# First phase of a hybrid decoder layer: GLU weights loaded as whole rows, later rows on the other queue, transposes of two tiles by transfers

## What was changed

`w_glu` comes as four blocks of two chunks (256 whole rows of 1024 columns), still on GpSimd's queue. In tile 0 the first two gate and two value groups are summed together, chunk by chunk, in four banks. Groups 4 to 7 follow groups 0 to 3 on SyncE's queue without a wait; groups 8 to 15 go behind `w_glu` on GpSimd's queue, with the convolution's first weights between and mask, mixing weights and biases after. Groups 8 to 15 are scaled into eight buffers where `w_uv` comes later, and SyncE transposes them by transfers straight into `hnT1`; `w_uv` waits for these. The halo rows move one tile later, and the order of the work on ScalarE and VectorE follows.

```diff
@@ -89,6 +89,10 @@
 
 class Ctx:
     pass
+
+
+def rows1(k, g):
+    return k.hs1[g % 2] if g < 4 else k.hs1w[(g - 4) % 8]
 
 
 def rows_landed(eng, k, n):
@@ -140,7 +144,7 @@
     k.ld_ident, k.ld_vec, k.ld_gb1, k.ld_bs, k.ld_bv = (load(n) for n in ("ident", "vec", "gb1", "bs", "bv"))
     k.ld_x = [load("x%d" % g) for g in range(NSUB)]
     k.ld_xh, k.ld_wst, k.ld_mask = load("xh"), load("wst"), load("mask")
-    k.ld_win = {n: load("win_" + n) for n in ("a0", "a1", "g0", "g1", "uv")}
+    k.ld_win = {n: load("win_" + n) for n in ("q0", "q1", "q2", "q3", "uv")}
     k.ld_tz = [load("tz%d" % i) for i in range(2)]
     k.ld_wout = load("wout")
     k.ld_wk, k.ld_wv, k.ld_wq, k.ld_wo = load("wk"), load("wv"), load("wq"), load("wo")
@@ -152,6 +156,7 @@
 
     k.tr_hs = [nc.alloc_semaphore("tr_hs%d" % i) for i in range(4)]
     k.tr_P = [nc.alloc_semaphore("tr_P%d" % i) for i in range(2)]
+    k.tr_x = [nc.alloc_semaphore("tr_x%d" % i) for i in range(8)]
 
 
     def flag(name):
@@ -218,7 +223,9 @@
     k.aTT = tile("aTT", R5, [128, 4, 65, 32], BF16)
     k.yT = tile("yT", R5, [128, 4, 65 * 32], BF16)
     k.junk1 = tile("junk1", R6, [128, D], BF16)
+
     k.hs1 = [tile("hs1_%d" % i, R6 + 2 * KB + 2 * KB * i, [128, D], BF16) for i in range(2)]
+    k.hs1w = [tile("hs1w%d" % i, R1 + 2 * KB * i, [128, D], BF16) for i in range(8)]
     k.gb1 = tile("gb1", R6 + 6 * KB, [128, D], F32)
     k.sig_t = [tile("sig%d" % i, R6 + 10 * KB + KB * i, [128, 512], BF16) for i in range(2)]
     k.a_t = [tile("a%d" % i, R6 + 12 * KB + KB * i, [128, 512], BF16) for i in range(2)]
@@ -294,20 +301,12 @@
     rows(2)
     rows(3)
     sp.dma_start(out=k.vec[:], in_=k.vec_d).then_inc(k.ld_vec, 16)
-
-    sp.wait_ge(k.ld_win["a0"], 16)
     for g in range(4, 8):
         rows(g)
-    sp.wait_ge(k.ld_win["a1"], 16)
-    for g in range(8, 12):
-        rows(g)
-    sp.dma_start(out=k.xhalo[0:32, :], in_=k.xh_d).then_inc(k.ld_xh, 16)
-    sp.dma_start(out=k.wst_f[:], in_=k.wst_d).then_inc(k.ld_wst, 16)
-    sp.dma_start(out=k.mask_f[:], in_=k.mask_d).then_inc(k.ld_mask, 16)
-    sp.dma_start(out=k.kc_t[:], in_=k.bs_d).then_inc(k.ld_bs, 16)
-    sp.dma_start(out=k.bv[:], in_=k.bv_d.partition_broadcast(128)).then_inc(k.ld_bv, 16)
-    for g in range(12, NSUB):
-        rows(g)
+
+    for g in range(8, NSUB):
+        sp.wait_ge(k.hs.sem, k.hs.count(0, g))
+        sp.dma_start_transpose(out=k.hnT1[:, :, g * 128:(g + 1) * 128], in_=rows1(k, g)[:]).then_inc(k.tr_x[g - 8], 16)
 
     for j in range(4):
         b, n = k.r1.find("mix", NT1 - 1, j)
@@ -391,13 +390,25 @@
 def pool_program(pool, k):
     w_in_v = k.w_in_d.rearrange("(k p) n -> p k n", p=128)
     pool.dma_start(out=k.identb[:], in_=k.ident_d).then_inc(k.ld_ident, 16)
-    for nm, src, dst in (("g0", 512, 512), ("a0", 0, 0), ("g1", 768, 768), ("a1", 256, 256)):
-        pool.dma_start(out=k.w_glu[:, :, dst:dst + 256], in_=w_in_v[:, :, src:src + 256]).then_inc(k.ld_win[nm], 16)
+
+    def rows(g):
+        pool.dma_start(out=k.h[:, g, :], in_=k.x_d[g * 128:(g + 1) * 128, :]).then_inc(k.ld_x[g], 16)
+
+
+    for i in range(4):
+        pool.dma_start(out=k.w_glu[:, 2 * i:2 * i + 2, :], in_=w_in_v[:, 2 * i:2 * i + 2, 0:D]).then_inc(k.ld_win["q%d" % i], 16)
+    for g in range(8, 12):
+        rows(g)
+    pool.dma_start(out=k.tc[:], in_=k.tz_d[:, 0:2]).then_inc(k.ld_tz[0], 16)
+    pool.dma_start(out=k.xhalo[0:32, :], in_=k.xh_d).then_inc(k.ld_xh, 16)
+    for g in range(12, NSUB):
+        rows(g)
+    pool.dma_start(out=k.wst_f[:], in_=k.wst_d).then_inc(k.ld_wst, 16)
+    pool.dma_start(out=k.mask_f[:], in_=k.mask_d).then_inc(k.ld_mask, 16)
+    pool.dma_start(out=k.kc_t[:], in_=k.bs_d).then_inc(k.ld_bs, 16)
+    pool.dma_start(out=k.bv[:], in_=k.bv_d.partition_broadcast(128)).then_inc(k.ld_bv, 16)
     pool.memset(k.tbd[0][:].rearrange("p r c t -> p (r c t)").bitcast(F32), 0.0).then_inc(k.zero.sem, k.zero.hit(0))
     pool.memset(k.ones_b[:], 1.0).then_inc(k.ones.sem, k.ones.hit())
-
-    pool.wait_ge(k.ld_win["a1"], 16)
-    pool.dma_start(out=k.tc[:], in_=k.tz_d[:, 0:2]).then_inc(k.ld_tz[0], 16)
     pool.wait_ge(k.ld_tz[0], 16)
     pool.wait_ge(k.zero.sem, k.zero.count(0))
     pool.wait_ge(k.ones.sem, k.ones.count())
@@ -412,6 +423,9 @@
     expand(pool, k, k.tbd_p, 1)
     pool.wait_ge(k.tbd_p.sem, k.tbd_p.count(1, 3))
     pool.dma_start(out=k.tc[:], in_=k.tz_d[:, 2:4]).then_inc(k.ld_tz[1], 16)
+
+    for i in range(8):
+        pool.wait_ge(k.tr_x[i], 16)
     pool.dma_start(out=k.w_uv[:], in_=w_in_v[:, :, 1024:2048]).then_inc(k.ld_win["uv"], 16)
 
 
@@ -509,18 +523,33 @@
     def A1(t, s):
         g = 4 * t + s
         pe.wait_ge(k.hs.sem, k.hs.count(0, g))
-        transposes(k.r1, ("A1", g), rows(k.hs1[g % 2]))
+        transposes(k.r1, ("A1", g), rows(rows1(k, g)))
 
     def hn1(q, t):
         return k.hnT1[:, q, 512 * t:512 * (t + 1)]
 
+    def glu_first():
+
+        four = []
+        for c in range(2):
+            for nm, c0 in (("g", 512), ("a", 0)):
+                b, n = k.r1.take("glu", 0, nm, c)
+                if n:
+                    pe.wait_ge(b.out, n)
+                four.append((b, c0 + c * 128))
+        for q in range(8):
+            if q % 2 == 0:
+                pe.wait_ge(k.ld_win["q%d" % (q // 2)], 16)
+            for b, c0 in four:
+                i = pe.matmul(b.f32(), lhsT=k.w_glu[:, q, c0:c0 + 128], rhs=hn1(q, 0), start=(q == 0), stop=(q == 7))
+                if q == 7:
+                    i.then_inc(b.full, 1)
+
     def glu_gate(t, c):
-        pe.wait_ge(k.ld_win["g%d" % (c // 2)], 16)
         b, n = k.r1.take("glu", t, "g", c)
         group(b, n, b.f32(), [(k.w_glu[:, q, 512 + c * 128:512 + (c + 1) * 128], hn1(q, t)) for q in range(8)])
 
     def glu_value(t, c):
-        pe.wait_ge(k.ld_win["a%d" % (c // 2)], 16)
         b, n = k.r1.take("glu", t, "a", c)
         group(b, n, b.f32(), [(k.w_glu[:, q, c * 128:(c + 1) * 128], hn1(q, t)) for q in range(8)])
 
@@ -541,23 +570,24 @@
         A1(0, s)
     for t in range(NT1):
         for s in range(4):
-            made(k.r1, "A1", 4 * t + s)
-        for c in range(4):
+            if t < 2:
+                made(k.r1, "A1", 4 * t + s)
+            else:
+                pe.wait_ge(k.tr_x[4 * t + s - 8], 16)
+        if t == 0:
+            glu_first()
+        for c in range(2 if t == 0 else 0, 4):
 
             glu_gate(t, c)
             if c == 3 and t == 0:
                 A1(1, 1)
-            elif c == 3 and t + 1 < NT1:
-                A1(t + 1, 3)
             glu_value(t, c)
             if t == 0 and c == 2:
                 A1(1, 0)
             elif t == 0 and c == 3:
                 A1(1, 2)
                 A1(1, 3)
-            elif t > 0 and t + 1 < NT1 and c < 3:
-                A1(t + 1, c)
-            if t == 1 and c == 2:
+            if t == 2 and c == 2:
                 pe.wait_ge(k.hs.sem, k.hs.count("halo"))
                 b, n = k.r1.take("halo")
                 if n:
@@ -567,9 +597,9 @@
                     i = pe.transpose(out=pv[:, q * 32:(q + 1) * 32], in_=k.hsh[0:32, q * 128:(q + 1) * 128],
                                      identity=k.identb[0:32, 0:32])
                 i.then_inc(b.full, 1)
-            if t == 2 and c == 0:
+            if t == 3 and c == 0:
                 halo()
-            if t == 2 and c == 1:
+            if t == 3 and c == 1:
 
                 pe.wait_ge(k.ones.sem, 1)
                 pe.wait_ge(k.wsT.sem, k.wsT.count())
@@ -833,21 +863,9 @@
         i.then_inc(k.rstd.sem, k.rstd.hit(key))
 
 
-    def stats1(t):
-        if t == 0:
-            half_stats1(0)
-            half_stats1(2)
-        else:
-            for s in range(4):
-                act.wait_ge(k.ld_x[4 * t + s], 16)
-                squares(0, 4 * t + s, k.junk1)
-            finish(0, 4 * t, 4 * t + 4)
-
-    def half_stats1(g):
-        for s in range(2):
-            act.wait_ge(k.ld_x[g + s], 16)
-            squares(0, g + s, k.junk1)
-        finish(0, g, g + 2)
+    def square1(g):
+        act.wait_ge(k.ld_x[g], 16)
+        squares(0, g, k.junk1)
 
     def sigmoid(t, c):
 
@@ -859,25 +877,43 @@
         i = act.activation(out=k.sig_t[c % 2][:], in_=b.f32(), func=AF.Sigmoid, bias=bias(4 + c))
         i.then_inc(b.out, 1)
 
-    stats1(0)
+    square1(0)
+    square1(1)
+    finish(0, 0, 2)
+    square1(2)
+    finish(0, 2, 3)
+    square1(3)
+    finish(0, 3, 4)
+    square1(4)
+    square1(5)
+    finish(0, 4, 6)
+    square1(6)
+
     act.wait_ge(k.ld_vec, 16)
-
     sigmoid(0, 0)
     sigmoid(0, 1)
-    half_stats1(4)
+    square1(7)
+    finish(0, 6, 8)
     sigmoid(0, 2)
-    half_stats1(6)
+    square1(8)
+    square1(9)
     sigmoid(0, 3)
-    stats1(2)
+    square1(10)
+    square1(11)
+    finish(0, 8, 12)
+    for c in range(4):
+        sigmoid(1, c)
+        square1(12 + c)
+    finish(0, 12, 16)
     act.wait_ge(k.ld_xh, 16)
     act.wait_ge(k.stat.sem, k.stat.n)
```

(66 more changed lines are left out.)

## What the kernel has to compute

```python
def rmsnorm(x, g):
    xf = x.astype(jnp.float32)
    y = xf * lax.rsqrt(jnp.mean(xf * xf, axis=-1, keepdims=True) + RMS_EPS)
    return (y * g.astype(jnp.float32)).astype(x.dtype)

def conformer_conv_group(za, zg, conv_w, conv_b, ln_g, ln_b):
    a = za * jax.nn.sigmoid(zg)
    a = causal_depthwise_conv(a, conv_w, conv_b)     # width 31, per channel
    return jax.nn.silu(layernorm(a, ln_g, ln_b))

# x (4, 4096, 1024) f32, w_in (1024, 2048): four blocks of 512 columns
hn = rmsnorm(h, norm_mix_g)
z = hn @ w_in + b_in
za, zg, zu, zv = jnp.split(z, [512, 1024, 1536], axis=-1)
conv_out = conformer_conv_group(za, zg, ...)
gm_out = gmlp_group(zu, zv, ...)
h = h + jnp.concatenate([conv_out, gm_out], axis=-1) @ w_out
h = h + cross_attention(rmsnorm(h, norm_xa_g), mn, ...)
h = h + swiglu(rmsnorm(h, norm_ffn_g), w_gate_up, w_down)
y = rmsnorm(h, final_norm_g)
```

## Where the time went without the edit

| | |
|---|---|
| time, median of 3 runs | 921.39 us (920.51 to 921.45) |
| the profiled execution | 919.6 us, span of its slowest core 918.3 us |
| spans of the eight cores | 909.4 to 918.3 us |
| TensorE (PE) busy | 826.4 us, 90% |
| VectorE (DVE), ScalarE (ACT), GpSimd (POOL) busy | 49%, 34%, 9% |
| TensorE busy, 0 to 110 us from the start | 74.0 us |
| granted clock, 50 to 80 us | 0.83 to 0.86 of full speed |
| PE idle for a transfer or a scaled row, in 0 to 150 us | 25.0 us before bank half psA's transposes, 3.0 us before psB's |

### Its profile

How to read it: one execution, slowest core, us unless ns; L and a number is a source line. 1 busy time by engine, 2 the same in 40 slices (tenths; PEclk the granted TensorE clock), 3 DMA queues, 4 the chain that set the end, 5 groups by cost and what they waited for, 6 DMA issues and landing times.

```text
span 918.3 us, 12628 instructions; the slowest of 8 cores (909.4 to 918.3 us)
## 1 busy us (share of the span) xinstructions
PE 826.4 (90%) x4182; PEld 404.9 (44%) x4256; DVE 446.4 (49%) x679; ACT 308.5 (34%) x589; POOL 80.6 (9%) x72
## 2 busy tenths in 40 slices
PE   1768999969999899999589999999999999999991
PEld 1334594434448344443234444444444444444440
DVE  2457555778673576775235323332333333344544
ACT  2653135556765444443011111111111111125662
POOL 3035003235100000001000000100001000000000
PEclk9989959989999999999889999999999999999996
DMA  9871614004999844356932000280000900001122
GB/s 176 197 231 28 112 17 77 1 1 61 188 180 175 143 79 83 70 104 87 183 74 47 1 1 1 39 134 0 1 1 2 158 14 1 1 24 69 70 92 115
DMA packets 79150, 69.68 MB, mean 76 GB/s; under 512 B 52048, under 2 KB 64336, under 8 KB 78832
## 3 DMA queue, kind: packets, MB, share of 16 engines
q0 software_dynamic: 22032, 34.11, 24.1%
q1 hardware_dynamic: 57056, 34.76, 15.7%
HBM read 82.01 MB, written 8.39 MB: 98 GB/s over the span
## 4 chain that ended last, share of the span: by engine, by line
PE 74%; DMA 7%; DVE 6%; issue 5%; ACT 4%; SPq 3%; POOL 1%; DVEq 0%; ACTq 0%; POOLq 0%
PE psB L489 36%; PE psA L489 32%; DMA sb_w_glu<-w_in 3%; SPq L331 3%; DMA sb_h<-x 2%; ACT sb_junk L815 1%; DMA sb_hnT<-sb_hs 1%; PE psA L702 1%; DVE sb_h L1323 1%; PE psB L601 1%; PE psA L601 1%; PE psB L600 1%; PE psA L600 1%; PE psB L702 1%; DMA sb_PT<-sb_P 1%
## 5 line engine op out<-in xcount | busy, mean ns | idle before, releaser
L1323 DVE TENSOR_TENSOR sb_h<-psB,sb_h 128x512 f32<-128x512 f32 x113 | 76.9, 690 | 60.9 <-PE psB L489 60.4
L815 ACT ACTIVATE sb_junk<-sb_h 128x1024 bf16<-128x1024 f32 x64 | 67.5, 1055 | 79.4 <-DVE sb_h L1323 64.8
L489 PE MATMUL psB<-sb_hnT,sb_wg 128*128 128x512 bf16 x335 | 81.5, 383 | 14.0 <-DMA sb_hnT<-sb_hs 13.3
L1065 ACT ACTIVATE sb_sg<-psB 128x512 f32<-128x512 f32 x43 | 25.7, 597 | 183.7 <-PE psB L489 183.6
L489 PE MATMUL psB<-sb_wd,sb_hmid 128*128 128x512 bf16 x349 | 84.3, 379 | 1.4 <-DVE sb_hmid L1454 1.1
L489 PE MATMUL psA<-sb_hnT,sb_wg 128*128 128x512 bf16 x354 | 84.4, 379 | 0.3
L1454 DVE TENSOR_TENSOR sb_hmid<-psB,sb_sg 128x512 bf16<-128x512 f32 x44 | 30.4, 692 | 110.2 <-PE psB L489 109.1
L1065 ACT ACTIVATE sb_sg<-psA 128x512 f32<-128x512 f32 x45 | 26.9, 597 | 167.4 <-PE psA L489 163.4
L489 PE MATMUL psA<-sb_hnT,sb_wu 128*128 128x512 bf16 x347 | 82.6, 379 | 0.2
L489 PE MATMUL psB<-sb_hnT,sb_wu 128*128 128x512 bf16 x346 | 82.3, 379 | 0.4
L489 PE MATMUL psA<-sb_wd,sb_hmid 128*128 128x512 bf16 x338 | 81.9, 379 | 0.5
(11 more groups left out here) (161 smaller groups left out, 1060.1 us busy)
## 6 DMA issues: line engine op xcount, KB each, us to landing
sb_h<-x SPq DMA_DIRECT2D x16, 512.0 KB, 11.2
out<-sb_yb SPq DMA_DIRECT2D x16, 512.0 KB, 2.7
sb_wg<-ffn_w_gate_up POOLq DMA_DIRECT2D x2, 1536.0 KB, 16.9
sb_wu<-ffn_w_gate_up POOLq DMA_DIRECT2D x2, 1536.0 KB, 25.9
sb_wd<-ffn_w_down POOLq DMA_DIRECT2D x2, 1536.0 KB, 33.9
sb_wg<-ffn_w_gate_up POOLq DMA_DIRECT2D x2, 1280.0 KB, 13.4
sb_wu<-ffn_w_gate_up POOLq DMA_DIRECT2D x2, 1280.0 KB, 21.0
sb_wd<-ffn_w_down POOLq DMA_DIRECT2D x2, 1280.0 KB, 26.4
```

The costliest lines, as they stand in the source:

```text
L489: i = pe.matmul(out, lhsT=l, rhs=r, start=(j == 0), stop=(j == m - 1))
L815: i = act.activation(out=junk[:], in_=k.h[:, g, :], func=AF.Square, accum_out=k.stat_t[:, si, g:g + 1])
L1065: act.activation(out=k.sgb[m % 2][:], in_=b.f32(), func=AF.Silu).then_inc(b.out, 1)
L1323: i = dve.tensor_tensor(out=k.h[:, g, hf * 512:(hf + 1) * 512], in0=b.f32(), in1=k.h[:, g, hf * 512:(hf + 1) * 512], op=ALU.add)
```

## Timing with the edit

New time over old: 0.9851, so faster.

| | before | after |
|---|---|---|
| median time | 921.39 us (5 runs, 920.51 to 921.6) | 907.32 us (4 runs, 906.81 to 908.18) |
| ratio, 95% interval | | 0.9851 (0.9839 to 0.9864), faster by 1.5% |
| profiled execution | 919.6 us | 906.81 us |
| span of its slowest core | 918.3 us (core 2) | 905.8 us (core 7) |
| convolution's first matmul, that core | 110.56 us | 96.56 us |

One further run of after took 1051.06 us with one die at a clock of 0.80; it is not in the comparison.

What follows compares the result with a forecast made beforehand. The prediction held that late weights and rows, not TensorE, pace the first projection until 110.56 us. Its terms sum to 92, 94 with a late start; 16 to 17 us saved should reach the end: 905 us, range 898 to 914.

Steps and rivals of the forecast that it cites:

- the convolution at 94 us: End of the first projection on TensorE: terms summing to 92 us, 94 with a late start, against 110.56 before.
- letting rows 4 to 7 land beside the weights, and the small loads behind the last rows: Loads in the first projection: x 8 to 11 land near 42 us, the last rows near 55 instead of 61.
- weights complete near 33 us, tile 0 at 41: Start of the first projection: w_glu and eight row groups complete near 33 us, not 40 or later; tile 0 ends near 41.
- summing chunks as they land helps tile 0: Tile 0 of the first projection: summing chunks as they land lets it end near 41 us.
- 14.1 us for a transpose by transfer: Transposes for tiles 2 and 3: each transfer taken to land in 14.1 us, as measured beside weight loads.
- The stall before tile 2: Between tiles 1 and 2: transposes land near 60 us, tile 1 ends at 56, so TensorE stalls about 4 us.
- The rival of eight queued transposes at 940 us: Transposes queue at about 14 us each among loads, tile 2 starts after 100, near 940 us; slower given 0.06.
- The sum: First projection: 26 start, 15 tile 0, 15 tile 1, 4 stall, 14 and 14 tiles 2 and 3, 4 rest: 92 us.
- their issue, forecast near 48 us: Tile 2's transposes by transfer: issued near 48 us, landing near 60.
- the stretch from tile 2 to the convolution: Last part of the first projection: 14 us each for tiles 2 and 3, 4 for halo, row sums and gaps.
- an allowance of 2 us: Added to the first projection's 92 us for a late start, giving 94.
- a granted clock of about 0.85 between 50 and 80 us: First projection before the change: with stalls, this clock makes up the rest of 86 us beyond some 70 of work.

## Afterwards

### Why the prediction was right in the time and wrong in where it comes from

**The main cause.** 921.39 us became 907.32, 14.07 us less, because TensorE starts the convolution at 96.56 us instead of 110.56 in the two profiled executions, and what follows is passed on unchanged (a load issued at 228.66 us before is issued at 214.43). The phase up to there begins 1.3 us later and is 15.3 us shorter. TensorE is idle in it for 6.9 us instead of 15.8: its waits for scaled rows, 8.8 us before, are gone, against 1.9 us for the transfers' transposes and 2.8 us instead of 1.1 for weights. And its transposes take 2.3 us instead of 8.2. No single part of the change carries the gain. With the transposes of tiles 2 and 3 put back on TensorE the kernel took 911.77 us, 0.44% or 4.1 us of the gain; with the weights back in column blocks, summed group by group, 911.61 us, 0.46% or 4.2 us; the new order of work on ScalarE and VectorE with the eight buffers and the later halo took 918.53 us without the other parts, 0.34% or 3.1 us under the kernel before; why these help was not taken apart. (Each is a difference of measured ratios, times 921 us.) With 0.07% for the load order they make 1.31% of the measured 1.49%, and the difference is within the noise.

**Right: the phase, its end, and that its gain is passed on.** The forecast was that TensorE reaches the convolution at 94 us and that nothing behind holds it back, since `w_uv` is not wanted until the convolution is through. It was 96.56, and the end moved by as much: from the convolution's start to its end a core needs 804.9 to 809.1 us before and 805.2 to 810.7 after. 905 us were forecast in a range of 898 to 914, and 907.32 measured.

**Wrong: that letting rows 4 to 7 land beside the weights, and the small loads behind the last rows, opens the phase.** This stood first among the reasons. The new load order alone took 920.73 us against 920.89, ratio 0.9998 (0.9988 to 1.0008), and the kernel after with the old order 907.54 us. On the kernel before it ends the wait for rows 8 (4.86 us) but makes TensorE wait 5.69 us for the weights that share the transfers. In the kernel after, rows 8 to 11 lie there before ScalarE gets to them: it squares row 11 at 48.90 us with no wait, and with the old order at 48.48, after a wait of 0.54 us. The old order even lets the weights land sooner, so that tile 1 begins at 46.13 us instead of 49.58; a granted clock of 0.50 for 4.9 us and a wait of 2.29 us before tile 2 use that up. The Trainium skill has the matter in "DMA: Bandwidth & Descriptors", section "Issuing engines are not separate DMA queues": transfers of all engines share the same 16 DMA engines, and another queue saves only the time of issuing. The trace agrees: with the new load order alone on the kernel before, the weights on GpSimd's queue landed in a median of 28.6 us instead of 22.5, since SyncE's queue brought rows beside them.

**Wrong in size: weights complete near 33 us, tile 0 at 41.** The last block was waited for until 36.11, as before the change (36.41), since two megabytes of rows land beside it (with these rows held back as before, TensorE waited for no block); tile 1 begins at 49.58 and ends at 63.55, not at 56. What the prediction said only in passing, that summing chunks as they land helps tile 0, is what makes the weights bearable: with whole rows and the first four sums behind the last block the kernel took 913.62 us and tile 1 began at 55.59. And what larger pieces gain is not tile 0 at all. In column blocks tile 1 begins at 48.88, but the weights take 28.8 us to land instead of 23.1 (medians of four), the rows queued behind them 43.0 instead of 38.5, and tile 2 stalls 4.73 us instead of 1.89.

**Wrong in size, to the safe side: 14.1 us for a transpose by transfer.** That row was read beside weight loads. Here the eight are issued from 55.29 us on, as the loads end (the DMA engines' busy share falls from 1.01 between 50 and 60 us to 0.36 in the next ten), and land in 3.1 to 5.1 us, with a median of 3.2. The stall before tile 2 was 1.89 us where 4 were forecast. The rival of eight queued transposes at 940 us therefore did not come. But their issue, forecast near 48 us, came 7 us later. The sum had no term for the work on these rows ahead of the transfers: ScalarE squared row 11 until 49.96 us, and VectorE then took 5.81 us to scale rows 8 and 9.

**Why the sum still came out.** Tile 1 ended 7.5 us late, but the transfers landed soon after it, and the stretch from tile 2 to the convolution took 31.1 us where 32 were forecast. Two errors of opposite sign, and an allowance of 2 us, left 2.6. That the time came out so close is in part luck.

**The clock.** Part of the lost time before was put down to a granted clock of about 0.85 between 50 and 80 us. After, it is 1.00 there, with TensorE busy 81% to 100% of each 10 us, but 0.75 from 36.11 to 43.00 us, behind the wait for the last weight block. Over the phase the GLU matmuls were busy for 62.2 us before and 60.8 after, so the clock is a small part of the gain: an estimate of 3 us at most, with 1.5 us for seven records that are missing before. What it alone is worth was not isolated.

### What to carry to other kernels

Ask of a transfer that is made to land earlier who takes it up next, and what it displaces: here the next engine was busy until the old arrival time, and the displaced weights cost as much as the wait that went. When weights arrive in pieces, cut them so that every piece feeds all the open sums, and sum as they land; the same pieces taken up only at the end were no better here than the old ones. Read the cost of a transfer from a stretch with the load it will meet.

### What the runs showed of the hardware

**VectorE beside GpSimd.** In the kernel after, GpSimd copies the convolution's weights from SBUF to SBUF between 48.22 and 56.96 us, and VectorE's scaling of rows 8 and 9, which has two tensors in SBUF as inputs, falls into it. The timelines of GpSimd and of VectorE:

```profile
48.22 8.74 POOL L385 COPY sb_tbd<-sb_tc 32x2048 bf16<-32x2048 bf16 x4 [32.06 <-DMA sb_tc<-tz]
```

```profile
52.23 5.81 DVE L1139 SCALAR_TENSOR_TENSOR sb_hs1w<-sb_h,sb_rstd,sb_gb 128x1024 bf16<-128x1024 f32 x2
...
59.44 2.44 DVE L1139 SCALAR_TENSOR_TENSOR sb_hs1w<-sb_h,sb_rstd,sb_gb 128x1024 bf16<-128x1024 f32 x2
```

Two take 5.81 us, the next two, alone, 2.44. The transfers of that time are not the reason: at 30.58 us two of the same kind took 2.48 us with the DMA engines' share at 1.04 and GpSimd still. One of the four copies took 2.70 us instead of 1.88. This lies on the chain of waits that leads to tile 2. The Trainium skill has it in "SBUF — State Buffer", section "Who interferes with whom": a VectorE instruction with two inputs in SBUF and a GpSimd instruction that reads SBUF block each other, as a lock and not as a share. The trace agrees that they hold each other up; whether by lock or by share it does not show. The copies are not wanted before the convolution at 96.56, so they could wait; this was not tried.

**TensorE behind a stall.** After TensorE had stood still for 4.73 us (column blocks) its next 32 matmuls took 9.64 us instead of 7.07, and after 11.29 us (whole rows summed late) 9.71. These two stalls cost some 2.6 us beyond their own length. The first 5 us behind each, in that order, columns as in the stretches above:

```profile
67.58:72.50 4.92, 4.92 (x12) 1.78 (x13) 0.65 (x1) 1.26 (x1) 0.00 (x0) 0.50 0.57 107
35.99:41.00 5.01, 5.01 (x12) 1.73 (x13) 0.00 (x0) 1.34 (x2) 0.00 (x0) 1.00 1.07 309
```

Both have 12 matmuls, about half of what full speed gives. In the first the granted clock is 0.50, the lower of its two levels. In the second the record reads 1.00, so that the clock is not shown to be the cause there. Nor does the length of the last stall alone set the price: behind the stall of 1.89 us in the kernel after the 32 took 7.07 us, and with the old load order 31 took 8.75 us behind one of 2.29 us.
